# Front of a two-layer diffusion trunk on one core: inputs first on the load queue, first modulation and scan projection by quarters

### Which function is being tuned?

```python
def modulation(cond, w, b):
    m = jax.nn.silu(cond) @ w + b                    # (1024) @ (1024, 6*1024)
    return m.reshape(cond.shape[0], 1, 6, D_MODEL)

def modulate_in(x, g, shift, scale):
    return rms_norm(x, g) * (1.0 + scale) + shift

def lru_mixer(h, h0_fwd, h0_bwd, w_in, conv_w, conv_b, gate_w, gate_b, lam, w_out):
    xb = h @ w_in                                    # (1024) @ (1024, 2*1280)
    gate = jax.nn.gelu(xb[..., :D_RNN])
    xr = centred_conv(xb[..., D_RNN:], conv_w, conv_b)
    y_f, h_f = rglru_scan(xr, gate_w[0], gate_b[0], lam[0], h0_fwd, False)
    y_b, h_b = rglru_scan(xr, gate_w[1], gate_b[1], lam[1], h0_bwd, True)
    return ((y_f + y_b) * gate) @ w_out, h_f, h_b

mc = modulation(c_ctx[None], mod_w[i], mod_b[i])     # the context tokens
ms = modulation(c, mod_w[i], mod_b[i])               # the latent tokens
hp = modulate_in(xp, norm_g[i, 0], mc[:, :, 0], mc[:, :, 1])
hs = modulate_in(xs, norm_g[i, 0], ms[:, :, 0], ms[:, :, 1])
```

### What does the change do?

The two input tensors move from ScalarE's queue to the head of SyncE's. Blocks 0 and 2 are each loaded and summed in two halves of 256 columns, with sums in banks 0 and 6, so that the first halves of both give scale and shift for the first quarter of the model rows (two tiles of 128). Part A's weights come as rows of tiles 0 and 1 (full 1280 columns) between the first and the second halves of the blocks, then tile 2, then tile 3. Part A is taken as ten chunks with contraction tiles 0 and 1, with the second halves of blocks 0 and 2 summed and turned between the chunks, and then ten chunks with tiles 2 and 3. The transposes of the identity between the first turn and part A go from 14 to 8. The remaining edits of the diff renumber semaphore values.

```diff
+FIRST_SUMS = (0, 6)
@@ SyncE
-            load_mod(0)
-            load_mod(2)
-            load_win("A")
+            def load_first(m, half):
+                src = a["mod_w"][0].rearrange("(k p) n -> p k n", p=P)
+                v = ring_view(f"mod{m}", KD, MB)
+                cols = slice(256 * half, 256 * half + 256)
+                done = sem[f"slot{P_SLOT[f'mod{m}']}_loaded"] if half else (s.end_gate_loaded, s.router_loaded)[m // 2]
+                for rows_ in ((slice(0, 3), slice(3, 6), slice(6, KD)) if half else (slice(0, KD),)):
+                    eng.dma_start(v[:, rows_, cols], src[:, rows_, m * MB + 256 * half:m * MB + 256 * half + 256])\
+                       .then_inc(done, 16)
+            def load_first_win(pieces):
+                src = a["lru_w_in"][0].rearrange("(k p) n -> p k n", p=P)[:, 0:4, R:2 * R]
+                v = ring_view("winA", 4, R)
+                for rows_, cols, done in pieces:
+                    eng.dma_start(v[:, rows_, cols], src[:, rows_, cols]).then_inc(done, 16)
+            eng.dma_start(x[:, 0, :], a["x_prompt"][0]).then_inc(s.x_loaded, 16)
+            eng.dma_start(x[:, 1, :], a["x_sample"][0]).then_inc(s.x_loaded, 16)
+            load_first(0, 0)
+            load_first(2, 0)
+            load_first_win([(slice(0, 2), slice(0, R), s.part0_loaded)])
+            load_first(0, 1)
+            load_first(2, 1)
+            load_first_win([(slice(2, 3), slice(0, R), s.slot2_loaded), (slice(3, 4), slice(0, HALF), s.slot2_loaded),
+                            (slice(3, 4), slice(HALF, R), s.slot2_loaded)])
             load_mod(1)
             eng.wait_ge(s.mod_summed, 1)
             load_mod(3)
@@ TensorE
-            def win(part, c):
-                if c == 0:
+            def win(part, c, k0=0, k1=4):
+                if c == 0 and k0 == 0:
                     eng.wait_ge(s.part0_loaded if part == "A" else s.part1_loaded, 16)
-                if c == 5:
+                if part == "B" and c == 5 or part == "A" and k0 and c == 0:
                     loaded(eng, f"win{part}")
-                for k in range(4):
+                for k in range(k0, k1):
...
+            def sum_first(m, half):
+                if half:
+                    loaded(eng, f"mod{m}")
+                else:
+                    eng.wait_ge((s.end_gate_loaded, s.router_loaded)[m // 2], 16)
...
+                for k in range(KD):
+                    g = 32 * (k % 4)
+                    ins = mm(PS[g:g + 32, FIRST_SUMS[half], cols], condT[:, k, at:at + 32], w[:, k, cols],
+                             k < 4 and i == 0, k >= 4 and i == 1)
+                if half:
+                    ins.then_inc(s.mod_summed, 1)
+            def turn_first(half):
+                eng.wait_ge(s.mod_dve, half + 1)
+                bank, first = mod_columns(0)
+                out = PS[:, bank, first:first + 32].rearrange("p (m n) -> p m n", n=16)
+                for i in (2 * half, 2 * half + 1):
+                    ins = mm(out[:, :, 2 * i:2 * i + 2], MOD_ROWS[0][:, i * P:(i + 1) * P],
+                             con[:, C_SEL:C_SEL + 2 * NS].rearrange("p (m s) -> p m s", s=NS), True, True)
+                ins.then_inc(s.mod_done, 1)
             eng.wait_ge(s.cond_ready, 1)
-            sum_mod(0)
+            sum_first(0, 0)
             eng.wait_ge(s.rows_loaded, 16 * ROW_REST)
             turn_rows(1, len(ROW_TILES))
-            sum_mod(2)
+            sum_first(2, 0)
             norm_turn(0, 0)
-            turn_mods(0)
+            turn_first(0)
             eng.wait_ge(s.vecs_ready, 3)
             norm_turn(0, 2)
-            keep_clock(4, 14)
+            keep_clock(4, 8)
             eng.wait_ge(s.hT_dve, 1)
             eng.wait_ge(s.hT_act, 1)
+            for c in range(4):
+                win("A", c, 0, 2)
+            sum_first(0, 1)
+            for c in range(4, 6):
+                win("A", c, 0, 2)
+            sum_first(2, 1)
+            for c in range(6, 8):
+                win("A", c, 0, 2)
+            turn_first(1)
+            for c in range(8, KR):
+                win("A", c, 0, 2)
+            eng.wait_ge(s.hT_dve, 2)
+            eng.wait_ge(s.hT_act, 2)
             for c in range(6):
-                win("A", c)
+                win("A", c, 2)
             sum_mod(1)
             for c in range(6, 9):
-                win("A", c)
+                win("A", c, 2)
             norm_turn(0, 1)
             sum_mod(3)
-            win("A", 9)
+            win("A", 9, 2)
             turn_mods(1)
@@ ScalarE
-            eng.dma_start(x[:, 0, :], a["x_prompt"][0]).then_inc(s.x_loaded, 16)
-            eng.dma_start(x[:, 1, :], a["x_sample"][0]).then_inc(s.x_loaded, 16)
...
-            input_of(0, 2)
+            input_of(0, 2, 0, 2)
             eng.wait_ge(s.early_ready, 2)
+            input_of(0, 2, 2, 4)
+            eng.wait_ge(s.early_ready, 3)
@@ VectorE
-            def first_input(half):
-                eng.wait_ge(s.mod_done, half + 1)
-                adaln_vectors(half, half + 1)
-                adaln_vectors(2 + half, 3 + half)
-                input_gain(0, 4 * half, 4 * half + 4)
-                dve.settle()
-                eng.tensor_copy(lam[:, 7:8], epsc).then_inc(s.early_ready, 1)
-                input_of(0, half)
+            def first_quarter(half):
+                if half:
+                    eng.wait_ge(s.mod_summed, 2)
+                else:
+                    eng.wait_ge(s.xT_turned, 1)
+                cols = slice(256 * half, 256 * half + 256)
+                eng.tensor_copy(MOD_ROWS[0][:, cols], PS[:, FIRST_SUMS[half], cols]).then_inc(s.mod_dve, 1)
+                if not half:
+                    eng.wait_ge(s.vecs_ready, 3)
                 eng.wait_ge(s.mod_done, half + 1)
+                bank, at = mod_columns(0)
+                lo = 2 * half
+                for m in (0, 2):
+                    dve.keep(eng.tensor_tensor(modT[:, 0, 4 * m + lo:4 * m + lo + 2], ...))
+                dve.settle()
+                input_gain(0, lo, lo + 2)
                 dve.settle()
                 eng.tensor_copy(lam[:, 7:8], epsc).then_inc(s.early_ready, 1)
+                input_of(0, 0, lo, lo + 2)
...
-            copy_mods(0)
-            eng.wait_ge(s.vecs_ready, 3)
-            first_input(0)
+            first_quarter(0)
+            first_quarter(1)
...
-            first_input(1)
+            second_input()
```

More of the change, by code:

```diff
@@ L434, in mod_copied @@
             if g < DVE_GROUPS:
-                eng.wait_ge(s.mod_dve, g + 1)
+                eng.wait_ge(s.mod_dve, g + 2)
             else:
@@ L739, in _ @@
                           (0, (s.mod_summed, 13)), (1, (s.mixer_done, 2)), ("in2", (s.mod_summed, 15)),
-                          (3, (s.mod_done, 4)), ("sh_up", (s.x_new, 2))])
+                          (3, (s.mod_done, 5)), ("sh_up", (s.x_new, 2))])
             def load_qkv(j):
@@ L783, in _ @@
                           ("in2", (s.mod_summed, 23)), ("down2", (s.mod_summed, 24)),
-                          ("down3", (s.mod_summed, 24)), ("down4", (s.mod_done, 8)), ("sh_up", (s.x_new, 6))])
+                          ("down3", (s.mod_summed, 24)), ("down4", (s.mod_done, 9)), ("sh_up", (s.x_new, 6))])
             extra_loads(1)
@@ L842, in norm_done @@
             def norm_done(n):
-                eng.wait_ge(s.hT_dve, 2 * (n + 1))
-                eng.wait_ge(s.hT_act, 2 * (n + 1))
+                eng.wait_ge(s.hT_dve, 2 * n + 3)
+                eng.wait_ge(s.hT_act, 2 * n + 3)
             def turn_gains(i):
@@ L907, in win @@
                              hT[:, 4 * "AB".index(part) + k, :], first, last)
-                if c == KR - 1 or part == "B" and c % 2:
+                if c == KR - 1 and k1 == 4 or part == "B" and c % 2:
                     ins.then_inc(s.win_done, 1)
@@ L946, in _ @@
             keep_clock(4, 16)
+            def sum_first(m, half):
[3 more added lines that the diff above has]
+                    eng.wait_ge((s.end_gate_loaded, s.router_loaded)[m // 2], 16)
+                w = ring_view(f"mod{m}", KD, MB)
+                i = MOD_GROUPS[0].index(m)
+                at = NS * (MOD_MOST - 1 - i)
+                cols = slice(256 * half, 256 * half + 256)
[5 more added lines that the diff above has]
+                    ins.then_inc(s.mod_summed, 1)
@@ L1029, in _ @@
             keep_clock(4, 9)
-            eng.wait_ge(s.hT_dve, 3)
+            eng.wait_ge(s.hT_dve, 4)
             norm_turn(1, 2)
-            eng.wait_ge(s.hT_act, 3)
+            eng.wait_ge(s.hT_act, 4)
             norm_turn(1, 3)
@@ L1155, in moe @@
                     norm_done(n)
-                eng.wait_ge(s.router_loaded, 16 * (L + 1))
+                eng.wait_ge(s.router_loaded, 16 * (L + 2))
                 w = router_w
@@ L1164, in moe @@
                 else:
-                    eng.wait_ge(s.early_ready, 4)
+                    eng.wait_ge(s.early_ready, 5)
                 for b in range(4):
@@ L1286, in one_pass @@
```

(57 more changed lines are left out.)

### What does the profiler show before the change?

The page is one execution under the profiler, slowest core; times in us unless marked ns, Lnnn a source line. Parts: engine busy times, 40 slices in busy tenths (PEclk is TensorE's granted clock), DMA queues, the critical chain, the costliest instruction groups (busy, mean ns, idle before and its releaser), DMA issues.

```text
span 1384.4 us, 24011 instructions
## 1 busy us (share of the span) xinstructions
PE 1293.0 (93%) x9537; PEld 664.9 (48%) x9587; DVE 465.1 (34%) x1180; ACT 342.9 (25%) x695; POOL 18.5 (1%) x23
## 2 busy tenths in 40 slices
PE   6989999999999988989989999999999998898995
PEld 4757647444444444443444554644544444343442
DVE  2456624323222222222231363542222222222223
ACT  2167033211221211111231243422122112111212
POOL 2100000000000000000000000000000000000000
PEclk9999999999999999999999999999999999999998
DMA  9786899899999999999998465999999999999992
GB/s 355 216 330 246 329 369 368 336 406 403 420 421 420 420 421 420 421 421 421 415 388 301 161 220 187 365 366 398 411 420 420 421 419 421 420 421 420 421 420 119
DMA packets 112812, 507.89 MB, mean 367 GB/s; under 512 B 19004, under 2 KB 23296, under 8 KB 62656
## 3 DMA queue, kind: packets, MB, share of 16 engines
q1 hardware_dynamic: 111152, 502.37, 90.7%
q0 software_dynamic: 1008, 2.45, 0.5%
q10 hardware_dynamic: 544, 1.54, 0.3%
HBM read 504.18 MB, written 2.14 MB: 366 GB/s over the span
## 4 chain that ended last, share of the span: by engine, by line
PE 64%; DMA 24%; DVE 4%; SPq 4%; ACT 2%; issue 2%; ACTq 0%; DVEq 0%
PE PS L830 63%; DMA ring<-in_moe_w_up 12%; DMA W<-in_moe_w_up 8%; SPq L553 2%; DMA W<-in_mod_w 2%; DMA ring<-in_moe_w_down 2%; DMA ring<-in_mod_w 1%; DVE W L2078 1%; SPq L556 1%; DVE hT L1946 0%; PE PS L1081 0%; SPq L567 0%; PE PS L838 0%; PE PS L1407 0%; ACT W L1680 0%
## 5 line engine op out<-in xcount | busy, mean ns | idle before, releaser
L830 PE MATMUL PS<-ring,W 128*32 128x512 f32 (+5 forms) x3112 | 583.0, 577 | 27.3 <-DMA ring<-in_moe_w_up 13.2
L830 PE MATMUL PS<-W 128*128 128x128 bf16 (+7 forms) x3114 | 481.2, 366 | 13.1 <-DMA ring<-in_moe_w_up 7.2
L830 PEld LDWEIGHTS PS<-ring,W 128*32 128x32 f32 (+2 forms) x3112 | 180.7, 121 | 246.8 <-issue 232.3
L830 PEld LDWEIGHTS PS<-W 128*128 128x128 bf16 (+4 forms) x3114 | 224.0, 111 | 134.9 <-issue 124.7
L830 PE MATMUL PS<-W,junk 128*128 128x128 bf16 x848 | 116.6, 219 | 0.0
L2209 DVE TENSOR_TENSOR diag<-PS,diag 128x512 f32<-128x512 f32 x100 | 69.2, 692 | 139.9 <-ACT diag L1734 139.9
L830 PE MATMUL PS<-ring,hT 128*128 128x512 f32 x256 | 114.4, 596 | 0.7 <-issue 0.4
L2186 DVE SCALAR_TENSOR_TENSOR W<-W,PS 128x256 f32<-128x256 f32 x52 | 25.0, 480 | 262.3 <-ACT W L1721 262.3
L2203 DVE COPY W<-PS 128x512 f32<-128x512 f32 x53 | 36.7, 692 | 221.3 <-PE PS L830 221.3
L830 PE MATMUL PS<-diag,W 128*128 128x512 bf16 (+2 forms) x374 | 101.2, 394 | 8.9 <-issue 7.9
L1734 ACT CAST diag<-PS 128x512 bf16<-128x512 f32 x100 | 58.6, 586 | 191.2 <-PE PS L830 191.2
(11 more groups left out here) (275 smaller groups left out, 837.0 us busy)
## 6 DMA issues: line engine op xcount, KB each, us to landing
ring<-in_moe_w_down SPq DMA_DIRECT2D x104, 1024.0 KB, 24.2
ring<-in_moe_w_gate SPq DMA_DIRECT2D x88, 1024.0 KB, 20.7
ring<-in_moe_w_up SPq DMA_DIRECT2D x88, 1024.0 KB, 24.3
W<-in_moe_w_gate SPq DMA_DIRECT2D x41, 1024.0 KB, 21.0
W<-in_moe_w_up SPq DMA_DIRECT2D x41, 1024.0 KB, 24.6
W<-in_moe_w_down SPq DMA_DIRECT2D x25, 1024.0 KB, 24.4
ring<-in_mod_w SPq DMA_DIRECT2D x32, 768.0 KB, 8.7
ring<-in_mod_w SPq DMA_DIRECT2D x14, 1024.0 KB, 11.3
```

The source lines that it names most:

```text
L830: return eng.matmul(out, lhsT, rhs, start=first, stop=last, skip_group_check=True)
```

### How fast was the old version?

| what | value |
|---|---|
| time, median of 3 runs (lowest to highest) | 1386.15 us (1386.1 to 1397.01) |
| the profiled execution, its own time | 1386.34 us |
| its span in the profile | 1384.4 us |
| TensorE matmul busy | 1293.0 us (93%) |
| DMA, mean over the span | 367 GB/s |
| chain that ended last, by engine | PE 64%, DMA 24%, DVE 4%, SPq 4% |
| weight packet sizes on SyncE's queue at the front | modulation 2 KB rows (512 columns), projection 2.5 KB rows |

### What did the forecast say?

The front was taken as bound first by transfers, then by TensorE. Part A 6.2 us sooner, 2.5 us moved behind its start, part B 3.6 us sooner, nearly all kept: 1386.15 - 3.5 = 1382.7 us, range 1380.2 to 1386.3.

### What happened to the run time?

About level: a run takes 0.27% less time than it did.

Over 20 runs each the changed kernel took 1383.86 us in the median (1380.58 to 1385.82) and the kernel before 1386.55 us. The ratio of the two is 0.9973 with a 95% interval of 0.9961 to 0.9984: 3.7 us faster, between 2.2 and 5.4. The medians themselves lie 2.7 us apart. The profiled execution took 1381.2 us, with a span of 1379.4 us.

The account below looks back on a forecast made before the run.

Parts of the forecast that it names:

- Less ahead of part A: Front, up to part A: 2.1 MB of 4.2 no longer needed first, so part A starts 6.2 us sooner, near 19.1 us.
- What moves behind the start: Between part A's and part B's starts: second halves' sums and turn add 2.5 us; part B starts 3.6 us sooner.
- What follows takes over the whole lead: Behind part B: a chain of TensorE, VectorE and ScalarE was to pass on nearly all of the 3.6 us lead.
- From there to the end: Rest of the kernel: expert loads follow buffers the chain frees, so nearly all reaches the end, 3.5 us off the time.
- The way to a slower kernel: Loads of the two blocks: 1 KB rows move at half rate, cost 12 us more queue, part B waits; about 1390 us.

### Why was the prediction right, and the step that missed?

**The main cause.** The kernel became faster because part A of the scan branch's projection needs only half of the two first modulation blocks, 2.1 MB less ahead of it in a queue that keeps the DMA engines 96% busy, and because the input tensors arrive in time for that: the sum that part A waits for started at 13.67 us, released by its load, where it had stood at 18.98. With the inputs alone moved to the head of the queue, nothing was gained: part B of the projection started 0.48 us sooner than in the old kernel (50.07 against 50.55 us), no more than traces differ at the front, and the time stayed (ratio 1.0001). With the halved blocks and the reordered part A alone, the inputs in their old place, part B started 1.92 us sooner, and the kernel took 0.9988 of the old time (0.9977 to 1.0). With both, part B started 4.31 us sooner in one trace and 3.64 in a second, more than the sum: with whole blocks the normed input waits for the block's weights, and without the early inputs the first halves' sum, done at 15.4 us, waits for the normed input (TensorE's idle time of 0.79 us ends with VectorE's normalisation). How much of what the early inputs add reaches the end is not shown: in the second trace VectorE's convolution, which follows part B, started no sooner (52.95 us) than without them (52.98), because TensorE's clock fell.

**Less ahead of part A: right.** The prediction let part A start 6.2 us sooner, near 19.1 us. It started at 18.11 and 18.79 in two traces, and at 18.60 with transposes added behind it: 6.5 to 7.2 us sooner. From the end of the half sum to part A it took 3.4 us (14.74 to 18.11) where a little under 4 was forecast. The prediction set that beside 6.3 us, which counts from the start of the old sum; from its end the old kernel took 4.4 us, so this path became 1 us shorter and not over 2. Most of the gain, 5.3 us, is the earlier sum.

**What moves behind the start: right.** From part A's start to part B's start the old kernel took 25.27 us, the changed one 28.13 and 28.12: 2.9 us more where 2.6 was forecast (6.2 gained at part A, 3.6 left at part B). Two half sums took 1.0 us each from their start to that of the next chunk (21.74 to 22.74 and 24.66 to 25.66) and the turn 0.4 us. So part B led by 4.3, 3.6 and 3.8 us in the three traces, and 3.6 was forecast.

**What follows takes over the whole lead: this step missed.** The prediction read the chain behind part B as fixed in length. In the first trace part B ran its first 5.3 us partly at a granted clock of 0.50, and 1.6 us of the lead were gone when ScalarE made its first copy; VectorE's convolution led by 2.7 us. In a second trace of the changed kernel 1.7 us went in the same place, and the convolution led by 1.95. With transposes in the 1.94 us in which TensorE waits for part B's input, the clock stayed at 1.00 and the convolution led by 3.8 us, in one trace. So the traces hand on 2.0 to 2.7 us where 3.5 was forecast, and the measured 3.7 us (2.2 to 5.4; in a second set of runs 3.1, 1.5 to 4.7) is too wide to tell these apart. That the forecast came as near to 3.7 as it did is in part luck.

**From there to the end: right up to 410 us, open behind it.** The lead of 2.74 us at the convolution is 2.77 at 410 us. The second trace keeps its lead as well: against the old kernel with the inputs moved, from the same set of runs, it led by 1.47 us at the convolution and by 1.41 at 410 us. Behind that TensorE waits for expert weights as well (18.9 us from 408 to 711 us in the old kernel, 17.9 in the changed one), so this chain alone no longer sets the time. From 410 us to the attention's start near 710 the two traces with whole blocks took 299.7 and 298.4 us, the four with halved ones 300.0 to 300.8; whether part of the lead goes there for good, six traces do not show. The profiled pair ends 5.0 us apart, but one kernel's runs spread over 5.2 us (1380.58 to 1385.82), so what it gains behind 710 us need not be the change's.

**The way to a slower kernel: did not come.** It was that rows of 1 KB move at half the rate of rows of 2 KB. From 18.5 to 22.0 us the changed kernel's queue moved little but the second halves, in rows of 1 KB (1233 of 1236 packets are under 2 KB); from 13.0 to 18.1 us the old kernel's moved the same blocks in rows of 2 KB. First the changed kernel, then the one before:

```profile
DMA packets 1236, 1.23 MB, mean 350 GB/s; under 512 B 51, under 2 KB 1233, under 8 KB 1236
```

```profile
DMA packets 1003, 1.98 MB, mean 388 GB/s; under 512 B 41, under 2 KB 41, under 8 KB 1003
```

So the short rows lost 10% of the rate, not half, and part B did not wait for its weights. An estimate from these two rates: the 4.2 MB of the two blocks cost the queue 1.2 us more, where the prediction's way to a slower kernel had 12. The Trainium skill, "DMA: Bandwidth & Descriptors", section Specifications, puts the smallest transfer that still runs at line rate at 512 B; here rows of 1 KB, above that size, moved at 350 GB/s against 388 for rows of 2 KB, and the measurement decides.

### What carries over to other kernels?

Where a stage is held by bytes in a queue, cut its first weights so that the first product can start on half of them, and put what else that product needs ahead of them: here early inputs alone brought the second part of the product nothing beyond what traces differ by, halved weights alone 1.9 us, and the two 3.6 to 4.3. Cutting shortens the rows, so read the rate of the short ones: here they cost 10% of it. Ask of each measure what ends the wait once the other has been taken, since a wait hidden behind a longer one costs nothing until that one is gone. And when a stage moves, read the granted clock where it lands, above all behind idle time on TensorE, before trusting that what follows keeps its length.

### What did the hardware show that was not expected?

TensorE's clock fell to half behind an idle time of 1.94 us in both traces of the changed kernel, where the idle time lay at 44.3 to 46.2 and at 45.0 to 46.9 us. It did not fall in the old kernel, with the same idle time at 48.6 to 50.5, nor in the old kernel with the inputs moved (48.1 to 50.0), nor with the quarters and the inputs back on ScalarE's queue, where the same order of work brought it to 46.7 to 48.6, nor in the one trace where transposes filled most of it. So the idle time alone is not enough for the fall. What else decides was not isolated: the kernel with the same order of work differs from the changed one, behind part A's start, by little but 1.7 to 2.4 us of delay.

A later place shows that such a fall need not hang on the kernel. Between 200 and 207 us all six traces have the same idle time of 2.25 us on TensorE, and in all six the clock falls near it, but not at the same moment. The kernel before and, behind it, the old kernel with the inputs moved, in a trace from the later runs:

```profile
200.00:216.00 16.00, 13.01 (x95) 8.89 (x88) 7.83 (x22) 7.37 (x17) 0.00 (x0) 0.89 1.02 421
200.00:216.00 16.00, 13.61 (x90) 10.01 (x83) 7.66 (x19) 6.93 (x15) 0.00 (x0) 0.79 1.01 421
```

The first trace of the changed kernel reads 0.89 like the old kernel, and the four of the later runs read 0.79, with and without the change; from 100 to 410 us they take 0.7 us longer (308.0 against 307.3). The same work, behind the same wait, met another clock. So two traces of the changed kernel do not show that the fall at part B belongs to the change; whether the old kernel never meets it there is open. The Trainium skill, "TensorE: Matmul & The Clock Gate", section "What's actually happening", has the monitor that sets this clock run free of the kernel's start, so that the point at which the clock changes varies from run to run. Falls at different moments behind the same wait agree with that, but no run here shows that it is the reason.
